# The second layer's feed-forward products by seven block products instead of eight

**Profiler page.** How to read it: one execution, slowest core, us unless ns; L and a number is a source line. 1 busy time by engine, 2 the same in 40 slices (tenths; PEclk the granted TensorE clock), 3 DMA queues, 4 the chain that set the end, 5 groups by cost and what they waited for, 6 DMA issues and landing times.

```text
span 1290.2 us, 24720 instructions
## 1 busy us (share of the span) xinstructions
PE 1252.8 (97%) x10118; PEld 1213.3 (94%) x10122; DVE 695.4 (54%) x1294; ACT 464.6 (36%) x539; POOL 186.6 (14%) x281
## 2 busy tenths in 40 slices
PE   6999998899999999999999999999999999999997
PEld 5979995678999999999999999999999999999996
DVE  5468897776365555555323346547555555542222
ACT  5242336652243334333222244344433334331110
POOL 1001002135221111111001110034111111110000
PEclk9999999999999999999999999999999999999997
DMA  6664312023032222222223231222222222222211
GB/s 222 170 121 139 123 34 80 1 101 99 1 137 98 98 90 75 96 98 90 90 90 102 98 131 66 98 68 82 84 96 98 98 92 74 94 90 91 90 63 66
DMA packets 26595, 120.40 MB, mean 93 GB/s; under 512 B 7880, under 2 KB 9224, under 8 KB 14504
## 3 DMA queue, kind: packets, MB, share of 16 engines
q1 hardware_dynamic: 21784, 107.67, 24.6%
q0 software_dynamic: 2048, 10.54, 2.4%
q10 hardware_dynamic: 2704, 1.35, 0.4%
HBM read 115.94 MB, written 3.61 MB: 93 GB/s over the span
## 4 chain that ended last, share of the span: by engine, by line
PE 91%; DVE 5%; issue 1%; ACT 1%; DMA 0%; DVEq 0%; SPq 0%; ACTq 0%
PE ps L889 22%; PE ps L890 22%; PE ps L892 22%; PE ps L1022 4%; PE ps L1025 3%; PE ps L1023 3%; PE ps L1294 2%; PE ps L971 2%; PE ps L1297 1%; PE ps L1295 1%; PE ps L955 1%; DVE xc L1565 1%; PE ps L936 1%; PE ps L1074 1%; PE ps L1095 1%
## 5 line engine op out<-in xcount | busy, mean ns | idle before, releaser
L889 PE MATMUL ps<-xh,w_h 128*128 128x260 f32 x1664 | 435.9, 283 | 0.1
L890 PE MATMUL ps<-xl,w_h 128*128 128x260 f32 x1664 | 434.5, 283 | 0.0
L892 PE MATMUL ps<-xh,w_l 128*128 128x260 f32 x1664 | 334.3, 282 | 0.0
L889 PEld LDWEIGHTS ps<-xh,w_h 128*128 128x128 f32 x1664 | 313.9, 189 | 0.5 <-DVE ut L2049 0.3
L890 PEld LDWEIGHTS ps<-xl,w_h 128*128 128x128 f32 x1664 | 313.3, 188 | 0.1
L1420 DVE TENSOR_TENSOR w_l<-w_raw,w_h 128x2048 fp32r<-128x2048 f32 (+1 forms) x94 | 213.0, 2266 | 158.4 <-ACT w_h L528 158.3
L892 PEld LDWEIGHTS ps<-xh,w_l 128*128 128x128 f32 x1664 | 256.1, 188 | 0.0
L528 ACT ACTIVATE w_h<-w_raw 128x2048 fp32r<-128x2048 f32 (+1 forms) x50 | 92.3, 1846 | 256.0 <-PE ps L892 209.3
L890 PE MATMUL ps<-hl,w_h 128*128 128x260 f32 x704 | 183.9, 282 | 0.0
L889 PE MATMUL ps<-hh,w_h 128*128 128x260 f32 x704 | 183.5, 282 | 0.0
L892 PE MATMUL ps<-hh,w_l 128*128 128x260 f32 x704 | 141.9, 283 | 0.0
(11 more groups left out here) (330 smaller groups left out, 1557.8 us busy)
## 6 DMA issues: line engine op xcount, KB each, us to landing
w_raw<-in_wstream SPq DMA_DIRECT2D x86, 1024.0 KB, 4.8
w_raw<-in_wstream SPq DMA_DIRECT2D x8, 768.0 KB, 4.1
res<-in_x_t SPq DMA_DIRECT2D x4, 520.0 KB, 7.2
out_y<-yt SPq DMA_DIRECT2D x8, 260.0 KB, 2.2
tab<-bias_by_distance SPq DMA_DIRECT2D x16, 128.0 KB
wor<-in_wstream SPq DMA_DIRECT2D x4, 512.0 KB, 5.7
wm<-in_sgu_w ACTq DMA_DIRECT2D x1, 512.0 KB, 3.5
sb_b<-in_sgu_b ACTq DMA_DIRECT2D x1, 512.0 KB, 4.2
```

Of the source, the lines that this page charges most:

```text
L889: pe.matmul(out[h], wh, hi[h], start=(first and k == 0), stop=False)
L890: pe.matmul(out[h], wh, lo[h], start=False, stop=False)
L892: ins = pe.matmul(out[h], wl, hi[h], start=False, stop=(last and k == nk - 1))
```

**Timings so far.**

- median of 3 runs: 1290.21 us (1290.14 to 1292.36)
- span of the profiled execution: 1290.2 us
- TensorE matmul busy: 1252.8 us, 97%
- VectorE busy: 695.4 us, 54%
- ScalarE busy: 464.6 us, 36%
- GpSimd busy: 186.6 us, 14%
- share of TensorE in the chain that ended last: 91%
- mean DMA rate: 93 GB/s

**Task.**

```python
def conv_ffn(hn, buf, w_up, cw, cb, w_down):
    g, u = split_cols(hn @ w_up, (D_FF, D_FF))
    gc, new_buf = causal_dwconv(g, buf, cw, cb)          # width 3, over tokens
    return (jax.nn.gelu(gc) * u) @ w_down, new_buf
...
        out, buf = conv_ffn(rmsnorm(yp, norm_ffn[layer]), jnp.zeros((bp, FFN_CONV - 1, D_FF), yp.dtype), *fw)
        yp = yp + out
...
    y_prompt = rmsnorm(yp, norm_final)
```

**Modification.** Two slabs of the up product become one double slab (512 inner rows paired two by two, four pairs, and 512 output rows), which is taken as a product of 2 x 2 blocks: two tiles of the inner dimension, two of the output, and the two token halves. The eight block products become seven (Winograd's form), named P1, P2, P6, Q5, P7, Q3 and Q4. Each takes one of seven forms of the activation and one of seven forms of the weights: three are stored blocks (P1, P2, Q3), four are sums (Q5 takes T1, P6 takes T2, P7 takes T3, Q4 takes T4). There are 11 double slabs for the up product and 8 for the down product (four chunks of the inner dimension with 3, 3, 3 and 2 pairs, by two halves of the output), and the down chunks stand between the up slabs. GpSimd forms the weight sums T1 to T4 and the form sums of the activations, and scales the gate rows with the norm. ScalarE and VectorE split each unit of 128 x 1024 into its halves, into a ring of four. P1, P6, P7 and Q4 accumulate in one pair of PSUM banks, with evacuations between them. The down products are added to the residual unit by unit. The state copies, the convolution (first tap now on ScalarE) and the gelu act on two slabs at once. All of it is written out without loops. Layer 0 is unchanged.

```diff
+PAIRS = NF // 2
+CHUNKS = [(0, 3), (3, 3), (6, 3), (9, 2)]
+FORM = {"P1": 0, "P7": 1, "P2": 2, "Q4": 3, "Q5": 4, "P6": 5, "Q3": 6}
+FIRST_ORDER = ("P1", "P2", "Q5", "P6", "Q3", "P7", "Q4")
+ORDER = ("P1", "P2", "P6", "Q5", "P7", "Q3", "Q4")
+def double_slabs():
+    up = lambda p: ("up", p, 0, 4)
+    down = lambda c: [("down", c, half, CHUNKS[c][1]) for half in range(2)]
+    return ([up(p) for p in range(4)] + down(0) + [up(p) for p in range(4, 7)] + down(1) +
+            [up(p) for p in range(7, PAIRS)] + down(2) + down(3))
+DS = double_slabs()
+NDS = len(DS)
+NUNITS = 7 * NDS
...
+            def unit_high(n):
+                d, name = n // 7, order_of(n // 7)[n % 7]
+                w = P * DS[d][3]
+                if name in ("P1", "P2", "Q3"):
+                    b = {"P1": 0, "P2": 1, "Q3": 3}[name]
+                    act.wait_ge(blk_in[b], BLK_IN[b] + 16 * (d + 1))
+                else:
+                    act.wait_ge(t_sum, T_SUM + 4 * d + {"Q5": 1, "P6": 2, "P7": 3, "Q4": 4}[name])
+                if n < 4:
+                    act.wait_ge(slab_done, S0["out_c"] + (3 if n < 2 else 4))
+                else:
+                    act.wait_ge(unit_mm, UNIT_MM + n - 3)
+                act.activation(uh[:, n % 4, :, 0:w], unit_source(n), ACT.Copy).then_inc(u_hi, 1)
...
+            def ffn1():
+                for d in range(NDS):
+                    kind, p, half, pairs = DS[d]
+                    for j, name in enumerate(order_of(d)):
+                        n = 7 * d + j
+                        if kind == "up" and EV[d, name][0] == "act":
+                            act.wait_ge(unit_mm, UNIT_MM + n + 1)
+                            src = both(bank_of(d, name))
+                            if name == "P1":
+                                act.wait_ge(u_scaled, U_SCALED + 2 * p)
+                                ins = act.activation(ub1[:], src, ACT.Copy)
+                            elif name == "P6":
+                                ins = act.activation(ub2[:], src, ACT.Copy)
+                            elif name == "Q5":
+                                act.wait_ge(ev_dve, EV_DVE + EV[d, "P2"][1])
+                                ins = act.activation(ub1[:], src, ACT.Copy)
+                            else:
+                                act.wait_ge(g_out, G_OUT + p)
+                                act.activation(gb[:, :, 2 + HT:2 + SEQ], src[:, :, 0:SEQ - HT], ACT.Copy)
+                                ins = act.activation(gb[:, :, 4 + SEQ:4 + SEQ + 22:3], src[:, :, SEQ - HT:HT], ACT.Copy)
+                            ins.then_inc(ev_act, 1)
+                        if d == 0 and j == 2:
+                            norm_root(4)
+                        if n + 4 < NUNITS:
+                            unit_high(n + 4)
+                        u = tail_step(d, j, "tap")
+                        if u is not None:
+                            up = DS[u][1]
+                            act.wait_ge(g_rest, G_REST + up + 1)
+                            act.wait_ge(st_pair, ST_PAIR + up + 1)
+                            if up >= 1:
+                                act.wait_ge(hf_lo, HF_LO + up)
+                            for r in range(2):
+                                act.activation(t1x[:, r, 0:GW - 2], gb[:, r, 0:GW - 2], ACT.Identity,
+                                               scale=col("ffn_w", 3 * NF + 2 * up + r),
+                                               bias=col("ffn_b", NF + 2 * up + r)).then_inc(tap_done, 1)
+                        u = tail_step(d, j, "gelu")
+                        if u is not None:
+                            act.wait_ge(conv_pair, CONV_PAIR + 2 * DS[u][1] + 2)
+                            act.activation(t1x[:, :, 0:GW - 2], t1x[:, :, 0:GW - 2], ACT.Gelu_apprx_tanh).then_inc(gelu_pair, 1)
+                        u = tail_step(d, j, "hi")
+                        if u is not None:
+                            act.wait_ge(hf_sum, HF_SUM + DS[u][1] + 1)
+                            act.activation(h_forms(DS[u][1])[:, 0], fs[:], ACT.Copy).then_inc(hf_hi, 1)
...
+                        if d == NDS - 1 and j == 6:
+                            act.wait_ge(ev_dve, EV_DVE + EV[d, "Q3"][1])
+                            act.activation(last_sq[:, 0:2, :], res[:, 5:8:2, :], ACT.Square).then_inc(last_sqs, 1)
+                            act.wait_ge(ev_dve, EV_DVE + EV[d, "Q4"][1])
+                            act.activation(last_sq[:, 2:4, :], res[:, 4:7:2, :], ACT.Square).then_inc(last_sqs, 1)
 
...
+            def product(d, j, name, some):
+                n = 7 * d + j
+                kind, p, half, pairs = DS[d]
+                bank = bank_of(d, name)
+                for ab in range(2):
+                    out = ps[:, bank + ab, 0:HT]
+                    for i in some:
+                        if d == 0:
+                            pe.wait_ge(xf_lo, XF_LO + (i + 1 if i < 3 or FORM[name] < 5 else 5))
+                        if kind == "down" and half == 0:
+                            pe.wait_ge(hf_lo, HF_LO + CHUNKS[p][0] + i + 1)
+                        x = xf[i] if kind == "up" else h_forms(CHUNKS[p][0] + i)
+                        wh, wl = (u[:, n % 4, ab, i * P:(i + 1) * P] for u in (uh, ul))
+                        xhi, xlo = x[:, 0, FORM[name], :], x[:, 1, FORM[name], :]
+                        start = i == 0 and name in ("P1", "P2", "Q5")
+                        pe.matmul(out, wh, xhi, start=start, stop=False, skip_group_check=True)
+                        pe.matmul(out, wh, xlo, start=False, stop=False, skip_group_check=True)
+                        ins = pe.matmul(out, wl, xhi, start=False, stop=(i == pairs - 1), skip_group_check=True)
+                return ins
+            def read_before(d, name):
+                if d < 0:
+                    return
+                who, value = EV[d, name]
+                pe.wait_ge(*((ev_act, EV_ACT + value) if who == "act" else (ev_dve, EV_DVE + value)))
+            def ffn1():
+                for j, name in enumerate(FIRST_ORDER[:3]):
+                    pe.wait_ge(u_lo, U_LO + j + 1)
+                    pe.wait_ge(b_free, G0["out_c"] + (3 if j < 2 else 4))
+                    product(0, j, name, range(3))
+                for j, name in enumerate(FIRST_ORDER[:3]):
+                    product(0, j, name, (3,)).then_inc(unit_mm, 1)
+                stats(4, (acc_done, 15))
+                for d in range(NDS):
+                    for j, name in enumerate(order_of(d)):
+                        if d == 0 and j < 3:
+                            continue
+                        pe.wait_ge(u_lo, U_LO + 7 * d + j + 1)
+                        if name == "P1":
+                            read_before(d - 2, "Q4")
+                            if d == 1:
+                                pe.wait_ge(rms_done, 5)
+                        elif name == "P2":
+                            read_before(d - 1, "P2")
+                        elif name == "Q5":
+                            read_before(d - 1, "Q3")
+                        else:
+                            read_before(d, {"P6": "P1", "P7": "P6", "Q3": "Q5", "Q4": "P7"}[name])
+                        product(d, j, name, range(DS[d][3])).then_inc(unit_mm, 1)
+            ffn1()
...
+            def unit_low(n):
+                w = P * DS[n // 7][3]
+                dve.wait_ge(u_hi, U_HI + n + 1)
+                tt(ul[:, n % 4, :, 0:w], unit_source(n), uh[:, n % 4, :, 0:w].bitcast(F32), ALU.subtract).then_inc(u_lo, 1)
...
+            def conv(u, r):
+                up = DS[u][1]
+                w = [col("ffn_w", (3 + tap) * NF + 2 * up + r) for tap in range(3)]
+                t, n = t1x[:, r, 0:GW - 2], GW - 2
+                dve.wait_ge(tap_done, TAP_DONE + 2 * up + r + 1)
+                ch.link(stt(t, gb[:, r, 1:n + 1], w[1], t, ALU.mult, ALU.add))
+                stt(t, gb[:, r, 2:n + 2], w[2], t, ALU.mult, ALU.add).then_inc(conv_pair, 1)
+            def gate_values(u):
+                up = DS[u][1]
+                h = fs[:, 0:4, :].rearrange("p (r h) c -> p r (h c)", r=2)
+                dve.wait_ge(gelu_pair, GELU_PAIR + up + 1)
+                dve.wait_ge(u_scaled, U_SCALED + 2 * up + 2)
+                tt(h[:, :, 0:SEQ], h[:, :, 0:SEQ], t1x[:, :, 0:SEQ], ALU.mult)
+                tt(h[:, :, SEQ:T], h[:, :, SEQ:T], t1x[:, :, SEQ + 2:GW - 2:3], ALU.mult).then_inc(h_pair, 1)
+            def forms_low(u):
+                up = DS[u][1]
+                f = h_forms(up)
+                dve.wait_ge(hf_hi, HF_HI + up + 1)
+                tt(f[:, 1], fs[:], f[:, 0].bitcast(F32), ALU.subtract).then_inc(hf_lo, 1)
+            def evacuate(d, name):
+                kind, p, half, pairs = DS[d]
+                dve.wait_ge(unit_mm, UNIT_MM + unit_of(d, name) + 1)
+                src = both(bank_of(d, name))
+                if kind == "up":
+                    if name == "P2":
```

(177 more changed lines are left out.)

240 lines of the change are left out of this document (160 added, 80 removed).

**Estimate beforehand.** TensorE was taken to bound the last two products, so the number of products sets the time: 1290.2 - 47.5 for fewer products + 15 for added waits = 1257.7, say 1258 us, range 1245 to 1277.

**Outcome.** Slower: a run takes 6.9% more time than it did.

The changed kernel took 1380.8 us (median of 4 runs, 1378.3 to 1382.8) against 1291.3 us: 1.069 times the time before, with a 95% interval from 1.067 to 1.071. It is slower by 89.5 us.

The account below looks back on a forecast made before the run.

Parts of the forecast that it names:

- The count of products: Last two products: 3168 recorded products become 2772, so 396 fewer at 0.12 us each take 47.5 us off the chain.
- The step that failed: Double slab of the first product: VectorE's about 18 us and GpSimd's about 17 both just fit beside TensorE's 20.2.
- The ring of hand-overs: Double slab of the first product: chained work takes about 22 us, 2 over TensorE's 20.2; five of eleven charged, 10 us.
- 15 us in all: Added time in the last two products: 10 us for five double slabs, 4 at the start, 1 at the end.
- The way to the other side: GpSimd and VectorE, both 90% busy, slow each other: 26 us in eleven slabs, 18 in eight; about 1307 us; chance slower 0.05.

**Why the prediction was wrong, point by point.**

**The main cause.** The forecast was 1258 us (1245 to 1277); the kernel took 1380.8, against 1291.3 before. The change took away 396 of 3168 products, 47.5 us of TensorE's time, and the kernel still got 89.5 us slower. Seven products need sums: weight sums (of weight blocks), form sums (of activation blocks) and, in this design, scalings of the gate rows. These were put on GpSimd, beside a VectorE that reads two SBUF inputs in most of its work (16 of 18 us a slab), half of it for low halves (what is left of a weight tile once its rounded high half is taken off). The two engines exclude each other there. With weight sums, form sums and gate scalings replaced by memsets of the same tiles and about the same length, so that GpSimd does little but write, the kernel took 1298.0 us: 82.9 us of the loss hang on GpSimd's reading. The Trainium skill says the same on its page "SBUF — State Buffer". By the section "Who interferes with whom" a VectorE instruction with two SBUF inputs contends with a GpSimd instruction that reads SBUF, not with one that only writes. By the section "SBUF: two separate sides" the one that starts first has the ports for its whole length and the other fully blocks. The traces agree: a low half of 1024 elements took 1.22 us alone, 3.08 us when it began 0.38 us behind a GpSimd sum of 2.38 us, and 1.22 us beside memsets.

**The count of products was right.** 2772 products were recorded from 891.8 us on, and where nothing is waited for, an up slab takes 20.2 us, as forecast.

**The step that failed.** The prediction gave VectorE "about 18" us of work for a double slab of the first product and GpSimd "about 17", held each alone against TensorE's 20.2, and found that both fit. Each figure was nearly right: by their unblocked durations the rows give 18 and 16. What was wrong is the overlap, since the two had to be added. Without VectorE's additions that read PSUM they make about 16 + 15 = 31 us, and the slab took 30.2. GpSimd's duration had come from instructions of the kernel before (1.31 us for 520 elements, 44 in the whole trace) none of which ran beside any VectorE instruction. Elsewhere the same trace had the blocking: around 885 us, beside VectorE's work with two inputs, the same size took 1.93 and 2.30 us. Two more runs show that the shared time counts, from either side. With the low halves replaced by a product with a constant, which takes 0.69 us unblocked instead of 1.22, and GpSimd untouched, the kernel took 1332.2 us. The weight sums moved to VectorE, where one takes about 1.2 us and not 2.4, gave 1341.7 us: more work on the busier engine made the kernel 39 us faster. The sum is not the whole account, though. With the weight sums alone as memsets (1329.9 us) it is about 22 us by the same count, and such slabs took 25 to 28.

**The ring of hand-overs was right in kind, at durations that do not hold.** The prediction had also summed the work that one up slab hands from engine to engine before the next can go on (form sums, three weight sums, gate, taps, gate product) to 22 us, 2 above TensorE's 20.2, and charged this to five slabs. Five slabs is what the trace has, but they took 29.9 to 30.2 us. With GpSimd hardly doing more than write, three of them took 21.5 to 22.0 us and two 24.5. The difference is blocking on the ring itself: two form sums at 1.67 in place of 0.74 us, one weight sum at 3.98 in place of 2.35, two low halves at 2.39 and 3.08 in place of 1.22, a scaling at 1.57 in place of 0.69 and the gate product at 2.13 in place of 1.22. That is 1.9 + 1.6 + 3.0 + 0.9 + 0.9 = 8.3 us, and 22 + 8.3 is about the 30.2.

**Places that the sum left out.** The prediction charged 15 us in all: 10 for the five up slabs, 4 at the start, 1 at the end. The trace has 57 us over the products in the up slabs behind the first, 22 in the first, 57 in the six large down slabs (three tile pairs deep), to which the sum had given nothing, and about 3 in the last two slabs and behind them. In a pair of down slabs the tail of the last up slab falls together with 14 evacuations, 14 low halves and 8 weight sums. This step fails even without the blocking. With GpSimd hardly doing more than write, 53 us were left instead of 15 (9 in the first slab, 13 in the other up slabs, 30 in the large down slabs), and 1298.0 us lies outside the range too. With the split of the forms of h put later in the order as well, the down slabs lost half of their 30, pairs took 34.6 to 36.5 us against 30.2 of products, and the kernel 1285.7 us, 0.4% under the kernel before. What bounds those slabs then was not taken apart further.

**The way to the other side was named, but priced too low.** The prediction's rival was that GpSimd and VectorE slow each other down, at 26 us for an up slab and 18 for a down slab, with a chance of 0.05. Its sum was wrong: 64 + 24 us against 47.5 give 1331 us, and the 1307 that it states leaves the 24 out. (The 24 also takes all eight down slabs as large; with two small ones, 18 us each would cost 33.) The mechanism was the right one, and the steady up slabs took 30 us and the large down slabs 23.5 to 25.7. Both engines were forecast near 90% of the stage, so what they do to each other was the question to put to the trace of the kernel before, which had the few places to answer it.

**The clock was a consequence, in the up slabs.** Products behind a wait started 0.22 us apart in place of 0.12; the granted clock was 0.50 from 967.9 to 971.0 us, behind a wait of 7.3 us, which is the lower of the two levels (1.2 GHz). All 283 of them cost 27 us. With 36 unused products put into each of the five longest waits the clock of such a slab rose from 0.84 to 0.95, and the time stayed at 1381.0 us. TensorE's speed behind those waits did not matter, since the ring set the slab. Whether it mattered in the down slabs is not shown.

**What stays open.** A version with all of its computation that keeps GpSimd from reading SBUF (sums made by the transfers themselves, say) was not tried. The run with memsets does not bound it: its memsets kept GpSimd's time in the ring, and VectorE kept its other work.

**What to carry to other kernels.**

Fewer products are paid for in elementwise sums, so here the block algorithm on TensorE became an elementwise problem. List per slab what VectorE does with two SBUF inputs and what GpSimd does that reads SBUF, and hold their sum, not each one, against TensorE's time. Here that sum was 31 us against 20. Durations taken from a trace hold only for the company they were measured in, so look for the rows where both engines ran at once, or add an unused stream of sums to the kernel to see it. Do not read a mean as a duration where some of the group was blocked; look at the shortest and the longest too. Where both are full, moving GpSimd's two-input work to VectorE, at half the duration, can help even if VectorE is the busier one.

**What the runs showed of the hardware that I had not expected.**

- Exclusion is whole, in both directions, and by order of start. In the kernel before, with 44 unused GpSimd sums in its last down product, the six low halves of 2048 elements beside them took 2.44 to 4.20 us against 2.29, and single sums up to 4.34 us against 2.34. In the changed kernel a form sum that began 0.16 us behind a low half took 1.66 us against 0.74, and the low half its usual 1.22.
- For a VectorE instruction with two inputs it is reading that counts: 104 memsets of 1024 elements in the same place left the low halves at 2.29 us and took 0.95 us each.
- VectorE's additions with one input in PSUM are outside of it: 0.69 us for 520 elements and 0.42 for 260, beside GpSimd's reads or not. The Trainium skill, page "SBUF — State Buffer", section "Who interferes with whom", has a VectorE instruction with at most one SBUF input outside of the contention, as long as it does not run in one of the modes that use both ports; these rows agree.
- One SBUF input alone does not free an instruction. A low half made by a constant (1024 elements, SBUF to SBUF) took 0.69 us unblocked and up to 2.87 beside GpSimd's reads. In the changed kernel the scaling of a residual tile (520 elements, the same kind of instruction) took 0.49 us alone and 2.50 when it began 0.15 us behind a GpSimd sum. With GpSimd writing only, two such scalings met memsets and took 1.07 and 1.25 us, so this kind is blocked by writes too.
